# Attention steps beside the last own blocks, B projection between the column tiles of the weighed-x stage

## The chip, the cores and the metric

One Trainium2 chip; the same program runs on its 8 cores, each with its own 64 of the 512 tokens and no exchange between cores. Every core reads all weights. The metric is the device time in microseconds (us) of the slowest core, lower is better.

## The reference

One decoder block on x of 512 x 2048, all in float32. What matters here is its middle:

```python
proj = xn @ w_in                      # 14 pieces: qa, fa, ia, ga, qb, kc, vc, ks, vs, kw, vw, nsa_g, merge_a, merge_b
oa = hgrn2_mixer(qa, fa, ia, ga, lb)  # gated linear recurrence, 8 heads of 128
ya = (rms(oa) * a_norm_g * silu(ga)) @ w_proj_a
ob = nsa_mixer(qb, kc, vc, ks, vs, kw, vw, nsa_g, ...)  # 16 heads of 64: compressed, selected and window attention
yb = ob @ w_proj_b
mix = (sigmoid(merge_a) * ya + sigmoid(merge_b) * yb) @ w_out
h = x + rms_norm(mix); out = h + rms_norm(swiglu(rms_norm(h)))
```

With 512 tokens the selected and the window attention see all past tokens, so each is one dense masked softmax.

## The kernel before, in words

**The stream.** All weights come through one stream of 512 loads of 512 KB, called units here and numbered 0 to 511 in their order (`weight_stream`). SP issues them one after another (L426); each goes to a slot of a ring of SBUF buffers, and before SP issues a load into a slot it waits until TensorE has done the unit that was there before (`wait_unit`, L393), or, for a slot that joins the ring late, the unit in `freed_by`. So the transfers can run ahead of TensorE by as many units as the ring has slots, and SP, which is one queue in order, stops at the first load whose slot is not free. The ring has 9 slots at first; 16 more join when V's last unit is done (`X_FREE`, where x_hi and x_lo lay), 4 when I13 is done (`SCORES_FREE`), 1 with I15 (`VALUES_FREE`), 4 with I15 (`Y_FREE`): 34 at the end. The first loads into the late slots are unit 156 (after V7), 205 (after I13) and 212 (after I15).

**The stages.** Rounds C, F0, F1, K, V project all 512 tokens (each unit is split into a high and a low part by ScalarE, L1002, and VectorE, L1340, and multiplied three times); own blocks (qa, sg, ma, qb, mb, 8 units each) project the core's own 64 tokens and are spread between the rounds' units. An own unit is `own_whole`; a block's result leaves PSUM by ScalarE (`take_own`, L1029, semaphore `own_taken`), which TensorE waits for ahead of the next block, and is then turned by 8 small matmuls (`turn`) and copied by ScalarE (`take_turn`). After V come the end of mb2 and mb3, then the weighed-x stage: 8 units X (x by token) and 16 units I. `weigh_x(d)` is 12 matmuls of 128x512 that weigh x with the recurrence's attention for column tile d, ScalarE takes it out (`take_weighed`, L1104), `project` multiplies it with unit I d. Then pb0 to pb3 (B projection, 4 units each), pa0 to pa3 (A projection), o0 to o3, the FFN g, u, d.

**The attention steps.** There are 16 (8 head pairs, selected and window). Step k is spread over places of the stream (`STEP_AT`): `score(k)` is three matmuls into PSUM bank 6, VectorE takes the row maximum (L1455), ScalarE the exponent (L1062), VectorE scales the probabilities (L1461 to L1465). `turn_probs` transposes them (4 matmuls, L544) `TURN_LAG` places later, ScalarE copies them (L1112), `weigh_values` multiplies with the values `VALUE_LAG` places later, VectorE copies every second result to `ob` (L1624). `score(k)` waits for the exponent of step k-1, since there is one bank. In the kernel before the places are mb3 1 and 4, the two weigh_x under X 0, and I0 to I15; the own unit, or project and weigh_x, of a place come behind its step.

**Order.** Each engine's program walks the stream and, at each place, does what `side` puts there, in program order. ScalarE and VectorE split the unit that lies 5 places ahead (`SPLIT_AHEAD`), or at the place of the split unit but one before it, whichever is later (`splits_at`). `past` (112 small matmuls) stands at mb3 3, its eviction (`round_att`, `rest_att`) at mb3 5, the sigmoids of the merge gates at I15 (L1239, L1240, with two table loads), the normalisation of the A mixer's output at pb0 and pb1 (L1245 to L1655).

Of the kernel before, what the change touches and what calls it, by code (L numbers as in the profile page):

```python
# [21 lines left out]
F32 = mybir.dt.float32  # L22
# [44 lines left out]
)  # L67
AFTER_ROUNDS = "mb3"
ROUND_NAMES = [r[0] for r in ROUNDS]
# [3 lines left out]
OWN_BANK = {b: 4 - (n + 1) % 2 for n, b in enumerate(FILLERS)}  # L73
OWN_BLOCKS = [b for r in ROUNDS for b in r[1] if b[:2] != "w1"] + [AFTER_ROUNDS] + FILLERS
LATE = ["pa0", "pa1", "pa2", "pa3"]
# [13 lines left out]
def weight_stream():  # L89
    stream, rest = [], []  # L90
    for name, own, between in ROUNDS:
        rest += [(b, q) for b in own for q in range(n_units(b))]
        for q in range(8):
            stream.append((name, q))
            stream += rest[:between[q]]
            rest = rest[between[q]:]
    assert not rest
    stream += [(AFTER_ROUNDS, q) for q in range(8)]
    for q in range(8):
        stream += [("X", q), ("I", 2 * q), ("I", 2 * q + 1)]  # L100
    order = FILLERS + LATE + [f"o{j}" for j in range(4)]
    for j in range(FB):
        order += [f"g{j}", f"u{j}"]
    order += [f"d{j}" for j in range(4)]
    for b in order:
        stream += [(b, q) for q in range(n_units(b))]
    return stream
# [17 lines left out]
def turn_places():  # L125

    places = {}
    for n, b in enumerate(OWN_BLOCKS):
        end = AT[b, n_units(b) - 1]
        after = [s for s in STREAM[end + 1:] if s[0] in ROUND_NAMES]  # L130
        if b[:2] == "qb":

            places[after[1][0], after[1][1], 0] = b
        elif after:
            places[after[0][0], after[0][1], 1] = b
        elif b == AFTER_ROUNDS:
            places["I", 0, 0] = b
        else:
            places[(OWN_BLOCKS + LATE)[n + 1], 2, 0] = b
    return places  # L140


TURN_AT = turn_places()
TURN_LAG, VALUE_LAG = 1, 3
STEPS = 2 * PAIRS

STEP_AT = {place: n for n, place in enumerate([("mb3", 1), ("mb3", 4), ("X", 0), ("X", 0, 1)] + [("I", d) for d in range(DT)])}

PARTS = ["cmp0", "cmp1", "q"]

SPLIT_AT = {("V", 4): "k0", ("V", 5): "q", ("V", 6): "k1", ("V", 7): "k2", ("mb3", 0): "k3"}

DECAYED_AT, PARTS_AT, SIGMOID_AT = ("mb3", 3), ("mb3", 5), ("I", 15)

SPREAD_AT = [("o0", q, 0) for q in (4, 5, 6, 7)] + [("g3", q, 0) for q in (4, 5, 6, 7)]

X_FREE = ("V", 7)
SCORES_FREE, VALUES_FREE, Y_FREE = ("I", 13), ("I", 15), ("I", 15)

# [5 lines left out]
def hybrid_block(nc, w, x_t, x_tok, x_own, w_gate, vecs, consts, mask, rope_k, pe, w2, b2, g_post, g_postf, out):  # L165
    with ExitStack() as ctx:
# [11 lines left out]
        for reader, places in ((X_FREE, [48 + 4 * r for r in range(16)]),  # L178
                               (SCORES_FREE, [121, Z_AT + 44, Z_AT + 48, Z_AT + 68]),
                               (VALUES_FREE, [Z_AT + 74]), (Y_FREE, [0, 4, 8, 112])):  # L180
            handed_back[AT[reader]] = handed_back.get(AT[reader], []) + list(range(len(slot_at), len(slot_at) + len(places)))
            slot_at += places
        raw = [at(f"w_raw{r}", [P, UNIT], F32, kb) for r, kb in enumerate(slot_at)]

# [52 lines left out]
        def z(name, shape, dt, kb):  # L237
            return at(name, shape, dt, Z_AT + kb)
# [59 lines left out]

        YB = z("gated_b", [P, 4, 4, OWN], F32, 12)
        MS = z("merged", [P, DT, OWN], F32, 20)  # L300
# [16 lines left out]
        wg_in, mask_in_s = sem("wg_in"), sem("mask_landed")  # L317
        landed = [sem(f"unit_landed{r}") for r in range(RAW_BASE)] + x_in + [wg_in, mask_in_s]
        landed += [sem(f"unit_landed{r}") for r in range(len(landed), len(slot_at))]
        hi_ready, lo_ready, unit_done, bank_done = sem("hi_ready"), sem("lo_ready"), sem("unit_done"), sem("bank_done")  # L320
        even_done = sem("even_half_done")
        vec_in, con_in, cmp_in, kcs_in = (sem(n) for n in ("vec_in", "con_in", "cmp_in", "kcs_in"))
        half_summed = sem("half_summed")
# [11 lines left out]
        hidden_out, hidden_turned = sem("hidden_out"), sem("hidden_turned")  # L335
        kd_ready, kd_in, blocks_ready, gelu_done, w2_done, cmp_biased, crot_done, kc_ready, vct_done, vc_ready = (
            sem(n) for n in ("kd_ready", "kd_in", "blocks_ready", "gelu_done", "w2_done",
                             "cmp_biased", "crot_done", "kc_ready", "vct_done", "vc_ready"))
# [25 lines left out]
        slot_of, before, use_of = [], [], []  # L364
        last, uses = {}, {}
        ring = list(range(RAW_BASE))


        freed_by = {r: reader for reader, slots in handed_back.items() for r in slots}
        added = 0  # L370
        for u in range(len(STREAM)):

            slots = handed_back.pop(u - RAW_BASE - added, [])
            ring = slots + ring
            added += len(slots)

            r = ring.pop(0)
            ring.append(r)
            slot_of.append(r)
            before.append(last.get(r))  # L380
            uses[r] = uses.get(r, 1 if RAW_BASE <= r < RAW_BASE + 10 else 0) + 1
            use_of.append(uses[r])
            last[r] = u
# [60 lines left out]
        def _(pool):  # L444
# [39 lines left out]

            pool.wait_ge(o_ready, PAIRS)
            pool.dma_start(XR[:], x_own).then_inc(gp_in, 16)
            pool.dma_start(GP[0:1], g_post).then_inc(gp_in, 16)

            pool.wait_ge(late_taken, 4)
            pool.dma_start(GPF[0:1], g_postf).then_inc(gpf_in, 16)  # L490

        @block.tensor
        def _(pe_):
# [155 lines left out]
            def side(name, q, s):  # L649
# [84 lines left out]
                if here == (*DECAYED_AT, 0):  # L734
                    past()
                if here == ("pb1", 1, 0):

                    pe_.wait_ge(ot_ready, 1)
                    pe_.wait_ge(exp_done, STEPS)
                    for c in range(4):  # L740
                        o = nc.tensor.transpose(ps[:, 6, c * P:(c + 1) * P], OT[:, c * P:(c + 1) * P], ident)
                    o.then_inc(ot_turned, 1)
# [165 lines left out]
            for u, (name, q) in enumerate(STREAM):  # L908
                if name in ROUND_NAMES:
                    all_tokens(u, name, q)  # L910
                elif name in OWN_BLOCKS:
# [17 lines left out]
                elif name == "I":  # L929
                    side(name, q, 0)  # L930
                    project(u, q)
                    if q + 2 < DT:
                        weigh_x(q + 2)
                elif name in ("w1k", "w1v"):
                    hidden_cmp(u, ("w1k", "w1v").index(name), q)
                elif name in LATE:
                    n = LATE.index(name)
                    if name == "pa0" and q == 0:
                        pe_.wait_ge(oa_ready, 1)
                    if q == 0 and n >= 2:  # L940
                        pe_.wait_ge(late_out, n - 1)
                    own_whole(u, name, q, OAF, n % 2, 3)
                elif name[0] == "o":
# [44 lines left out]
        def _(act):  # L988
# [106 lines left out]
            def take_weighed(d):  # L1095
                if d % 2:
                    act.wait_ge(unit_done, AT["X", d // 2] + 1)
                else:
                    act.wait_ge(y_done, d // 2 + 1)
                if d < 2:  # L1100
                    wait_unit(act, AT[AFTER_ROUNDS, 7])
                else:
                    wait_unit(act, AT["I", d - 2])
                act_fn(YF[d % 2][:], ps[:, d % 2, :], ACT.Identity, scale=col(V_PRE, d)).then_inc(yf_ready, 1)  # L1104
# [39 lines left out]
            def side(name, q):  # L1144
# [77 lines left out]
                if here in SPLIT_AT:  # L1222
# [3 lines left out]
                    else:  # L1226
                        round_keys(int(what[1]))
                if here == PARTS_AT:
                    for c in range(NT):
                        round_att(c)  # L1230
                if here == ("X", 0):
# [4 lines left out]
                if here == SIGMOID_AT:  # L1236
# [4 lines left out]
                    load_root()  # L1241
                if here == ("pb0", 0):
                    wait_unit(act, AT["I", DT - 1])
                    for c in range(4):
                        act_fn(OSQ[:, c * P:(c + 1) * P], ps[:, 2, c * P:(c + 1) * P], ACT.Square, accum_out=ors[:, c:c + 1])  # L1245
                    act.drain()
                    act_fn(ors[:], ors[:], ACT.Sqrt, bias=eps[:, 0:1], scale=1.0 / P).then_inc(ostd_ready, 1)
# [81 lines left out]
        def _(dve):  # L1329
# [145 lines left out]
            def side(name, q):  # L1475
# [149 lines left out]
                if here in SPLIT_AT:  # L1625
# [9 lines left out]
                    else:  # L1635
# [215 lines left out]
```

## Time and profile before

| | us |
|---|---|
| median of 3 runs | 995.99 (994.82 to 996.82) |
| the profiled execution's own time | 991.45 |
| its span, slowest core (core 2) | 989.7 |
| spans of all cores | 982.3 to 989.7 |
| granted clock, mean of each core | 0.986 to 0.995 |
| TensorE busy on core 2 | 874.8 (88%) |
| bytes moved on core 2 | 277.36 MB, mean 280 GB/s |

Of the span, the chain of work that ended last is 44% TensorE and 38% DMA. Times in rows count from the span's start on core 2. A TensorE row of matmuls is pipelined: the cost of one piece of work is the time from its start to the start of the next. An own unit is 4 records (float32 matmuls are recorded as two each).

### The profile page before, as it was taken

To read this page: it belongs to the slowest core of one execution; us is meant where nothing else is said; L and a number is where in the kernel's file an instruction comes from. 1 tells how busy PE (TensorE), PEld (TensorE's weight loads), DVE (VectorE), ACT (ScalarE), POOL (GpSimd) and SP (SyncE) were. 2 spreads that over 40 slices of the span, in tenths; PEclk is the share of its full clock that TensorE was granted. 3 is DMA by queue.
4 is the path that set the end of the run, shared out by engine and by line. 5 is a ranking of instruction groups with operands and counts; after the bars stand their busy time and mean duration, and the time that the engine had idled before them with its cause. 6 is when DMAs were issued, how large, how long until landed. Compare 5 with 4: busy or idle time off the path is not lost.

```text
span 989.7 us, 11336 instructions; the slowest of 8 cores (982.3 to 989.7 us)
## 1 busy us (share of the span) xinstructions
PE 874.8 (88%) x4475; PEld 445.5 (45%) x4475; DVE 242.5 (25%) x417; ACT 206.3 (21%) x335; POOL 28.8 (3%) x29
## 2 busy tenths in 40 slices
PE   8999999999999999999999998787777777776765
PEld 6676875565666665777743343122221222111110
DVE  5756333323436425333111020000000000000001
ACT  4532432122232223433321230010000001000000
POOL 5400000000000000000000000000000000000000
PEclk9999999999999999999989999999999999999999
DMA  8967667898977679973499999999999999999995
GB/s 262 324 185 225 186 197 222 268 281 272 280 233 206 191 214 298 341 240 128 157 322 338 327 331 335 326 342 322 343 323 341 326 341 326 333 334 330 341 329 193
DMA packets 77572, 277.36 MB, mean 280 GB/s; under 512 B 8768, under 2 KB 8816, under 8 KB 77456
## 3 DMA queue, kind: packets, MB, share of 16 engines
q1 hardware_dynamic: 76800, 274.38, 86.0%
q0 software_dynamic: 720, 2.26, 0.9%
q8 instruction: 36, 0.59, 0.3%
q14 instruction: 16, 0.13, 0.0%
HBM read 275.03 MB, written 0.52 MB: 278 GB/s over the span
## 4 chain that ended last, share of the span: by engine, by line
PE 44%; DMA 38%; ACT 1%; DVE 1%; issue 0%; SPq 0%; DVEq 0%; ACTq 0%
PE ps L495 43%; DMA w_raw<-in_w 38%; PE ps L544 1%; DVE y L1739 0%; SPq L426 0%; ACT L993 0%; ACT L1239 0%; ACT junk L1137 0%; DVE o_by_token L1648 0%; ACT merge_gates_b L1240 0%; PE ps L723 0%; ACT w_hi L1002 0%; ACT o_sq L1245 0%; DVE att_lo L1472 0%; DVE h L1680 0%
## 5 line engine op out<-in xcount | busy, mean ns | idle before, releaser
L495 PE MATMUL ps<-w_raw,h_gained 128*64 128x512 f32 x704 | 186.2, 623 | 54.1 <-DMA w_raw<-in_w 52.7
L495 PE MATMUL ps<-w_raw,hidden 128*64 128x512 f32 x352 | 96.3, 626 | 39.5 <-DMA w_raw<-in_w 39.4
L495 PEld LDWEIGHTS ps<-w_raw,h_gained 128*64 128x64 f32 x704 | 38.7, 137 | 183.2 <-DMA w_raw<-in_w 141.9
L1340 DVE TENSOR_TENSOR w_lo<-w_raw,w_hi 128x1024 fp32r<-128x1024 f32 x56 | 72.0, 1287 | 170.3 <-ACT w_hi L1002 170.2
L495 PE MATMUL ps<-x_hi,w_hi 128*128 128x512 f32 x256 | 103.9, 410 | 4.0 <-ACT w_hi L1002 3.6
L495 PE MATMUL ps<-w_raw,own_x 128*64 128x512 f32 x448 | 105.0, 601 | 0.8 <-ACT own_out L1029 0.8
L495 PE MATMUL ps<-x_lo,w_hi 128*128 128x512 f32 x256 | 99.4, 393 | 0.0
L495 PE MATMUL ps<-x_hi,w_lo 128*128 128x512 f32 x256 | 99.4, 393 | 0.0
L1002 ACT ACTIVATE w_hi<-w_raw 128x1024 fp32r<-128x1024 f32 x56 | 59.2, 1057 | 160.6 <-DMA w_raw<-in_w 137.9
L495 PEld LDWEIGHTS ps<-w_raw,hidden 128*64 128x64 f32 x352 | 18.8, 136 | 115.0 <-DMA w_raw<-in_w 95.0
L1696 DVE TENSOR_SCALAR up_out<-ps,rstd_h 128x512 f32<-128x512 f32 x11 | 8.3, 751 | 219.5 <-PE ps L495 219.5
L495 PEld LDWEIGHTS ps<-x_hi,w_hi 128*128 128x128 f32 x256 | 48.3, 189 | 30.3 <-issue 16.4
L495 PEld LDWEIGHTS ps<-w_raw,own_x 128*64 128x64 f32 x448 | 28.6, 136 | 55.4 <-issue 53.6
L495 PEld LDWEIGHTS ps<-x_hi,w_lo 128*128 128x128 f32 x256 | 48.4, 189 | 10.8
L495 PEld LDWEIGHTS ps<-x_lo,w_hi 128*128 128x128 f32 x256 | 48.6, 190 | 8.9
L1294 ACT ACTIVATE own_out<-ps,rstd_h 128x512 f32<-128x512 f32 x11 | 7.6, 687 | 187.4 <-PE ps L495 187.4
L495 PEld LDWEIGHTS ps<-consts,own_out 128*128 128x128 f32 (+1 forms) x280 | 33.9, 189 | 18.7 <-issue 16.2
L495 PE MATMUL ps<-consts,own_out 128*128 128x64 f32 (+1 forms) x280 | 36.2, 274 | 0.0
L495 PE MATMUL ps<-w_raw,merged 128*64 128x512 f32 x128 | 31.3, 597 | 0.0
L1312 ACT ACTIVATE own_out<-ps 128x512 f32<-128x512 f32 x4 | 2.4, 597 | 131.1 <-PE ps L495 131.1
L1717 DVE TENSOR_TENSOR y<-ps,g_postf 64x512 f32<-64x512 f32 x4 | 2.7, 682 | 103.0 <-ACT junk L1137 103.0
L495 PE MATMUL ps<-att_hi,w_hi 128*128 128x512 f32 x64 | 26.9, 420 | 1.2 <-DVE att_lo L1472 1.2
(284 smaller groups left out, 856.8 us busy)
## 6 DMA issues: line engine op xcount, KB each, us to landing
w_raw<-in_w SPq DMA_DIRECT2D x504, 512.0 KB, 18.3
x_in<-in_x_t SPq DMA_DIRECT2D x8, 512.0 KB, 13.5
w_raw<-in_x_tok SPq DMA_DIRECT2D x8, 512.0 KB, 18.5
cmp_in_k<-cmp_in_k POOLq DMA_DIRECT2D x2, 256.0 KB, 5.2
cmp_in_v<-cmp_in_v POOLq DMA_DIRECT2D x2, 256.0 KB, 8.0
rope_k<-in_rope_k POOLq DMA_DIRECT2D x1, 512.0 KB, 6.6
x_own<-in_x_own POOLq DMA_DIRECT2D x1, 512.0 KB, 9.4
out<-y SPq DMA_DIRECT2D x4, 128.0 KB, 2.3
```

The source lines that it names most:

```text
L495: return nc.tensor.matmul(o, l, r, start=start, stop=stop, skip_group_check=True)
L544: o = nc.tensor.transpose(ps[:, 5, c * P:(c + 1) * P], PB[k % 3][:, c * P:(c + 1) * P], ident)
L1002: act_fn(whi[n % SPLIT_RING][:], raw[r][:], ACT.Copy).then_inc(hi_ready, 1)
L1294: act_fn(og[j % 2][:], ps[:, 4 * (j % 2), :], ACT.Identity, scale=rh[:]).then_inc(gate_out, 1)
L1312: act_fn(ob[j % 2][:], ps[:, j % 2, :], ACT.Copy).then_inc(d_out, 1)
L1340: tt(low[r][:], raw[r][:], whi[p][:].bitcast(F32), SUB).then_inc(lo_ready, 1)
L1696: ts(ou[j % 2][:], ps[:, 4 * (j % 2) + 1, :], rh[:], None, MUL).then_inc(up_out, 1)
L1717: tt(Y[:, j * T:(j + 1) * T], ps[0:OWN, 2 + j % 2, :], GPF[:, j * T:(j + 1) * T], MUL).then_inc(d_gained, 1)
```

## The change

The V round carries two own units after each V unit (mb0, mb1) in place of up to four; mb2 and mb3 follow V7 whole. The 16 steps stand at mb1 6, mb1 7, mb2 0 to 7 and mb3 0 to 5, with lags 2 and 4 (before 1 and 3), so that their last values are weighed under X 0. `past` moves to mb2 2, its eviction to mb2 4 to 7 one token tile each, the sigmoids to I1. In the stage of X and I, one unit of pb0, pb1, pb2 follows each of I0 to I11, and weigh_x(d+2) moves behind it. 11 slots (where keys, probabilities and the rest of attention lay) join the ring when X0 is done; six of them take one unit each and leave again, since x_own, g_post, h and scratch lie there later. The loads of x_own and g_post on POOL wait for the units in four of those. Unit 185 is the first load into the 11 slots; the first into the 4 slots freed by I15 is unit 225. The A mixer's normalisation moves to I15, pb3 0 and pa0 0.

```diff
-    ("V", ("mb0", "mb1", "mb2"), (2, 3, 3, 2, 3, 3, 4, 4)),
+    ("V", ("mb0", "mb1"), (2, 2, 2, 2, 2, 2, 2, 2)),
-AFTER_ROUNDS = "mb3"
+AFTER_ROUNDS = ["mb2", "mb3"]
...
-    stream += [(AFTER_ROUNDS, q) for q in range(8)]
-    for q in range(8):
-        stream += [("X", q), ("I", 2 * q), ("I", 2 * q + 1)]
-    order = FILLERS + LATE + [f"o{j}" for j in range(4)]
+    stream += [(b, q) for b in AFTER_ROUNDS for q in range(8)]
+    for d in range(DT):
+        if d % 2 == 0:
+            stream.append(("X", d // 2))
+        stream.append(("I", d))
+        if d < 12:
+            stream.append((FILLERS[d // 4], d % 4))
+    order = FILLERS[3:] + LATE + [f"o{j}" for j in range(4)]
...
-TURN_LAG, VALUE_LAG = 1, 3
+TURN_LAG, VALUE_LAG = 2, 4
-STEP_AT = {place: n for n, place in enumerate([("mb3", 1), ("mb3", 4), ("X", 0), ("X", 0, 1)] + [("I", d) for d in range(DT)])}
+STEP_AT = {place: n for n, place in enumerate(
+    [("mb1", 6), ("mb1", 7)] + [(b, q) for b in AFTER_ROUNDS for q in range(8)] + [("X", 0), ("X", 0, 1)])}
...
-DECAYED_AT, PARTS_AT, SIGMOID_AT = ("mb3", 3), ("mb3", 5), ("I", 15)
+DECAYED_AT, SIGMOID_AT = ("mb2", 2), ("I", 1)
+PARTS_AT = [("mb2", 4), ("mb2", 5), ("mb2", 6), ("mb2", 7)]
...
-SCORES_FREE, VALUES_FREE, Y_FREE = ("I", 13), ("I", 15), ("I", 15)
+HEADS_FREE, Y_FREE = ("X", 0), ("I", 15)
...
-                               (SCORES_FREE, [121, Z_AT + 44, Z_AT + 48, Z_AT + 68]),
-                               (VALUES_FREE, [Z_AT + 74]), (Y_FREE, [0, 4, 8, 112])):
+                               (HEADS_FREE, [Z_AT + kb for kb in (28, 32, 36, 40, 52, 56)] + [121] + [Z_AT + kb for kb in (44, 48, 68, 72)]),
+                               (Y_FREE, [0, 4, 8, 112])):
...
+        once = [slot_at.index(Z_AT + kb) for kb in (28, 32, 36, 40, 52, 56)]
...
-            slots = handed_back.pop(u - RAW_BASE - added, [])
-            ring = slots + ring
-            added += len(slots)
-
+            for reader in [v for v in handed_back if v <= u - len(ring)]:
+                ring = handed_back.pop(reader) + ring
             r = ring.pop(0)
-            ring.append(r)
+            if r not in once:
+                ring.append(r)
...
-            pool.wait_ge(o_ready, PAIRS)
+            for r in once[0:4]:
+                wait_unit(pool, last[r])
             pool.dma_start(XR[:], x_own).then_inc(gp_in, 16)
...
                         own_whole(u, name, q, OBF, OWN_BANK[name], 3)
+                        d = 4 * FILLERS.index(name) + q
+                        if d < 12:
+                            weigh_x(d + 2)
...
-                    if q + 2 < DT:
+                    if q >= 12 and q + 2 < DT:
                         weigh_x(q + 2)
...
-                if here == ("pb0", 0):
+                if here == ("I", DT - 1):
                     wait_unit(act, AT["I", DT - 1])
...
-                if here == ("pb0", 1):
+                if here == ("pb3", 0):
                     dve.wait_ge(ostd_ready, 1)
...
-                if here == ("pb1", 1):
+                if here == ("pa0", 0):
                     dve.wait_ge(ot_turned, 1)
```

## Rows read from the trace of the kernel before

**Rows 1.** The page's part 2: GB/s that the DMA engines moved, 40 equal slices

```profile
GB/s 262 324 185 225 186 197 222 268 281 272 280 233 206 191 214 298 341 240 128 157 322 338 327 331 335 326 342 322 343 323 341 326 341 326 333 334 330 341 329 193
```

**Rows 2.** The chain of waits in order of time: start us, us, what

```profile
584.14 19.97 DMA w_raw<-in_w
...
961.79 17.87 DMA w_raw<-in_w
```

**Rows 3.** Windows: busy time of each engine, then granted clock, DMA share, GB/s

```profile
375.00:405.00 30.00, 27.96 (x240) 16.06 (x236) 15.02 (x28) 13.41 (x25) 0.00 (x0) 1.00 0.95 311
...
436.00:487.00 51.00, 51.00 (x456) 37.57 (x457) 15.14 (x37) 18.93 (x34) 0.00 (x0) 1.00 0.39 133
...
520.00:980.00 460.00, 365.21 (x1520) 104.38 (x1518) 26.18 (x50) 34.62 (x71) 0.49 (x1) 0.99 0.99 331
497.00:507.00 10.00, 8.18 (x28) 3.65 (x28) 2.69 (x7) 1.87 (x6) 0.00 (x0) 0.67 1.00 313
```

**Rows 4.** Timeline of TensorE, end of the I stage: start us, us, what, idle before

```profile
487.50 0.51 PE L495 MATMUL ps<-att_hi,w_hi 128*128 128x512 f32 x1
...
490.98 1.92 PE L495 MATMUL ps<-w_raw,weighed_x 128*64 128x128 f32 x32
```

**Rows 5.** Timeline of TensorE, from V's last unit to I0

```profile
374.67 3.65 PE L495 MATMUL ps<-w_raw,own_x 128*64 128x512 f32 x16
379.14 1.08 PE L495 MATMUL ps<-w_raw,own_x 128*64 128x512 f32 x4 [0.82 <-ACT own_out L1029]
380.16 0.39 PE L495 MATMUL ps<-mask_bf,ident_bf 128*128 128x512 bf16 x1
...
382.14 1.10 PE L495 MATMUL ps<-consts,own_out 128*128 128x64 f32 x8
...
396.54 0.47 PE L495 MATMUL ps<-att_hi,w_hi 128*128 128x512 f32 x1 [1.22 <-DVE att_lo L1472]
...
406.83 0.66 PE L544 MATMUL ps<-consts,probs 128*128 128x128 f32 x4 [0.54 <-ACT merge_gates_b L1049]
```

**Rows 6.** Timeline of TensorE, one place of the I stage

```profile
474.50 0.69 PE L495 MATMUL ps<-probs_t,values 128*64 128x64 f32 x16
475.12 0.65 PE L544 MATMUL ps<-consts,probs 128*128 128x128 f32 x4
475.61 0.38 PE L495 MATMUL ps<-mask_bf,ident_bf 128*128 128x512 bf16 x1
...
476.57 1.09 PE L495 MATMUL ps<-w_raw,weighed_x 128*64 128x128 f32 x16
477.60 0.50 PE L495 MATMUL ps<-att_hi,w_hi 128*128 128x512 f32 x1
```

**Rows 7.** Timeline of VectorE: keys behind V7, then one step's softmax

```profile
376.38 0.69 DVE L1639 TENSOR_TENSOR keys_lo_over_hi<-keys,keys_lo_over_hi 64x512 fp32r<-64x512 f32 x1
...
408.40 0.69 DVE L1455 TENSOR_REDUCE negmax<-ps 128x1 f32<-128x512 f32 x1 [0.64 <-PE ps L495]
...
409.94 0.16 DVE L1461 RECIPROCAL rsum<-expsum 128x1 f32<-128x1 f32 x1 [0.84 <-ACT probs L1062]
...
410.42 0.49 DVE L1465 TENSOR_SCALAR probs<-probs,rsum 128x512 f32<-128x512 f32 x1
```

**Rows 8.** Timeline of ScalarE and VectorE: a unit's split, and the sigmoids

```profile
404.88 0.69 ACT L1104 ACTIVATE weighed_x<-ps,vecs 128x512 f32<-128x512 f32 x1 [0.88 <-PE ps L495]
405.46 1.05 ACT L1002 ACTIVATE w_hi<-w_raw 128x1024 fp32r<-128x1024 f32 x1
...
406.54 1.23 DVE L1340 TENSOR_TENSOR w_lo<-w_raw,w_hi 128x1024 fp32r<-128x1024 f32 x1 [2.13 <-ACT w_hi L1002]
...
491.33 1.28 ACT L1239 ACT_TABLE_LOAD   x1
...
495.94 0.20 ACT L993 ACTIVATE root_warm<-zero 128x1 f32<-128x1 f32 x1
```

**Rows 9.** The page's part 6: the load of x_own, KB, us to landing

```profile
x_own<-in_x_own POOLq DMA_DIRECT2D x1, 512.0 KB, 9.4
```

More of the change, by code:

```diff
@@ L73 @@
 OWN_BANK = {b: 4 - (n + 1) % 2 for n, b in enumerate(FILLERS)}
-OWN_BLOCKS = [b for r in ROUNDS for b in r[1] if b[:2] != "w1"] + [AFTER_ROUNDS] + FILLERS
+OWN_BLOCKS = [b for r in ROUNDS for b in r[1] if b[:2] != "w1"] + AFTER_ROUNDS + FILLERS
 LATE = ["pa0", "pa1", "pa2", "pa3"]
@@ L135, in turn_places @@
             places[after[0][0], after[0][1], 1] = b
-        elif b == AFTER_ROUNDS:
+        elif b == AFTER_ROUNDS[-1]:
             places["I", 0, 0] = b
@@ L143 @@
 TURN_AT = turn_places()
-TURN_LAG, VALUE_LAG = 1, 3
+TURN_LAG, VALUE_LAG = 2, 4
 STEPS = 2 * PAIRS
-STEP_AT = {place: n for n, place in enumerate([("mb3", 1), ("mb3", 4), ("X", 0), ("X", 0, 1)] + [("I", d) for d in range(DT)])}
+STEP_AT = {place: n for n, place in enumerate(
+    [("mb1", 6), ("mb1", 7)] + [(b, q) for b in AFTER_ROUNDS for q in range(8)] + [("X", 0), ("X", 0, 1)])}
 PARTS = ["cmp0", "cmp1", "q"]
-SPLIT_AT = {("V", 4): "k0", ("V", 5): "q", ("V", 6): "k1", ("V", 7): "k2", ("mb3", 0): "k3"}
-DECAYED_AT, PARTS_AT, SIGMOID_AT = ("mb3", 3), ("mb3", 5), ("I", 15)
+SPLIT_AT = {("V", 4): "k0", ("V", 5): "q", ("V", 6): "k1", ("V", 7): "k2", ("mb2", 0): "k3"}
+DECAYED_AT, SIGMOID_AT = ("mb2", 2), ("I", 1)
+PARTS_AT = [("mb2", 4), ("mb2", 5), ("mb2", 6), ("mb2", 7)]
 SPREAD_AT = [("o0", q, 0) for q in (4, 5, 6, 7)] + [("g3", q, 0) for q in (4, 5, 6, 7)]
 X_FREE = ("V", 7)
-SCORES_FREE, VALUES_FREE, Y_FREE = ("I", 13), ("I", 15), ("I", 15)
+HEADS_FREE, Y_FREE = ("X", 0), ("I", 15)
 V_PRE, V_PREF, V_AN, V_L0, V_L1, V_B1K, V_B1V, V_N = 0, 16, 32, 40, 48, 56, 58, 60
@@ L178, in hybrid_block @@
         for reader, places in ((X_FREE, [48 + 4 * r for r in range(16)]),
-                               (SCORES_FREE, [121, Z_AT + 44, Z_AT + 48, Z_AT + 68]),
-                               (VALUES_FREE, [Z_AT + 74]), (Y_FREE, [0, 4, 8, 112])):
-            handed_back[AT[reader]] = handed_back.get(AT[reader], []) + list(range(len(slot_at), len(slot_at) + len(places)))
+                               (HEADS_FREE, [Z_AT + kb for kb in (28, 32, 36, 40, 52, 56)] + [121] + [Z_AT + kb for kb in (44, 48, 68, 72)]),
+                               (Y_FREE, [0, 4, 8, 112])):
+            handed_back[AT[reader]] = list(range(len(slot_at), len(slot_at) + len(places)))
             slot_at += places
+        once = [slot_at.index(Z_AT + kb) for kb in (28, 32, 36, 40, 52, 56)]
         raw = [at(f"w_raw{r}", [P, UNIT], F32, kb) for r, kb in enumerate(slot_at)]
@@ L297, in hybrid_block @@
         OBF = z("ob", [P, PAIRS, OWN], F32, 66)
-        YB = z("gated_b", [P, 4, 4, OWN], F32, 12)
+        YB = z("gated_b", [P, 4, 4, OWN], F32, 4)
         MS = z("merged", [P, DT, OWN], F32, 20)
@@ L317, in hybrid_block @@
         wg_in, mask_in_s = sem("wg_in"), sem("mask_landed")
-        landed = [sem(f"unit_landed{r}") for r in range(RAW_BASE)] + x_in + [wg_in, mask_in_s]
+        vec_in, con_in, cmp_in, kcs_in, kd_in = (sem(n) for n in ("vec_in", "con_in", "cmp_in", "kcs_in", "kd_in"))
+        small_loads = [(s, 1) for s in x_in] + [(wg_in, 1), (mask_in_s, 1), (vec_in, 1), (con_in, 1)]
+        landed = [sem(f"unit_landed{r}") for r in range(RAW_BASE)] + [s for s, loads in small_loads]
         landed += [sem(f"unit_landed{r}") for r in range(len(landed), len(slot_at))]
@@ L321, in hybrid_block @@
         even_done = sem("even_half_done")
-        vec_in, con_in, cmp_in, kcs_in = (sem(n) for n in ("vec_in", "con_in", "cmp_in", "kcs_in"))
         half_summed = sem("half_summed")
@@ L335, in hybrid_block @@
         hidden_out, hidden_turned = sem("hidden_out"), sem("hidden_turned")
-        kd_ready, kd_in, blocks_ready, gelu_done, w2_done, cmp_biased, crot_done, kc_ready, vct_done, vc_ready = (
-            sem(n) for n in ("kd_ready", "kd_in", "blocks_ready", "gelu_done", "w2_done",
+        kd_ready, blocks_ready, gelu_done, w2_done, cmp_biased, crot_done, kc_ready, vct_done, vc_ready = (
+            sem(n) for n in ("kd_ready", "blocks_ready", "gelu_done", "w2_done",
                              "cmp_biased", "crot_done", "kc_ready", "vct_done", "vc_ready"))
@@ L364, in hybrid_block @@
         slot_of, before, use_of = [], [], []
-        last, uses = {}, {}
+        last, uses = {}, {RAW_BASE + n: loads for n, (s, loads) in enumerate(small_loads)}
         ring = list(range(RAW_BASE))
         freed_by = {r: reader for reader, slots in handed_back.items() for r in slots}
-        added = 0
         for u in range(len(STREAM)):
-            slots = handed_back.pop(u - RAW_BASE - added, [])
-            ring = slots + ring
-            added += len(slots)
+            for reader in [v for v in handed_back if v <= u - len(ring)]:
+                ring = handed_back.pop(reader) + ring
             r = ring.pop(0)
-            ring.append(r)
+            if r not in once:
+                ring.append(r)
             slot_of.append(r)
             before.append(last.get(r))
-            uses[r] = uses.get(r, 1 if RAW_BASE <= r < RAW_BASE + 10 else 0) + 1
+            uses[r] = uses.get(r, 0) + 1
             use_of.append(uses[r])
@@ L483, in _ @@
             pool.dma_start(kcs[:], rope_k).then_inc(kcs_in, 16)
-            pool.wait_ge(o_ready, PAIRS)
+            for r in once[0:4]:
+                wait_unit(pool, last[r])
             pool.dma_start(XR[:], x_own).then_inc(gp_in, 16)
             pool.dma_start(GP[0:1], g_post).then_inc(gp_in, 16)
-            pool.wait_ge(late_taken, 4)
+            pool.wait_ge(m_ready, 4)
             pool.dma_start(GPF[0:1], g_postf).then_inc(gpf_in, 16)
@@ L735, in side @@
                     past()
-                if here == ("pb1", 1, 0):
+                if here == ("pa0", 0, 0):
                     pe_.wait_ge(ot_ready, 1)
@@ L938, in _ @@
                     if name == "pa0" and q == 0:
+                        side(name, 0, 0)
                         pe_.wait_ge(oa_ready, 1)
@@ L941, in _ @@
                         pe_.wait_ge(late_out, n - 1)
-                    own_whole(u, name, q, OAF, n % 2, 3)
+                    own_whole(u, "first" if (name, q) == ("pa0", 0) else name, q, OAF, n % 2, 3)
                 elif name[0] == "o":
@@ L1100, in take_weighed @@
                 if d < 2:
-                    wait_unit(act, AT[AFTER_ROUNDS, 7])
+                    wait_unit(act, AT[AFTER_ROUNDS[-1], 7])
                 else:
@@ L1227, in side @@
                         round_keys(int(what[1]))
-                if here == PARTS_AT:
-                    for c in range(NT):
-                        round_att(c)
+                if here in PARTS_AT:
+                    round_att(PARTS_AT.index(here))
                 if here == ("X", 0):
@@ L1639, in side @@
                         tt(KS[1][kv][0:DH], Kb[DH:P, kv, :], KS[1][kv][DH:P].bitcast(F32), SUB).then_inc(ks_ready, 1)
-                if here == PARTS_AT:
-                    for c in range(NT):
-                        rest_att(c)
-                if here == ("pb0", 1):
+                if here in PARTS_AT:
+                    rest_att(PARTS_AT.index(here))
+                if here == ("pb3", 0):
                     dve.wait_ge(ostd_ready, 1)
```

## The prediction

> **What bounds the kernel now.** I read the slices first: DMA moves 320 to 340 GB/s from slice 20 (495 us) on, and 128 and 157 GB/s in slices 18 and 19 [rows 1]. The chain of waits says the same from the other side: from 584 us to the last load's landing at 961.79 + 17.87 = 979.66 us it is almost only transfers of units [rows 2]. So the end is set by how many units are still to be moved once the transfers run without a stop, and time is lost only where they stand still. The windows show where: from 436 to 487 us the DMA share is 0.39 at 133 GB/s while TensorE is busy all of the 51 us; from 520 to 980 it is 0.99 at 331 GB/s [rows 3]. The 436 to 487 stretch alone lost 51 x (331 - 133)/331 = 30 us of transfers. The reason is in the ring: with 25 slots SP stops until TensorE, in the I stage, finishes a unit; the load of unit 205 waits for I13, whose project ends at 487.5 us, and I15 ends at 490.98 + 1.92 = 492.9 [rows 4]. From I13 on 307 units (205 to 511) land in 979.7 - 487.5 = 492.2 us. At 331 GB/s one unit of 524,288 bytes takes 1.584 us, 307 take 486.3; 5.9 us remain for the first landing and for x_own, 512 KB more on the same engines [rows 9].
>
> **What the end hangs on afterwards.** Count the slots of the new ring. At V7 it has 9 + 16 = 25, at X0 11 more, of which six serve once: 30 stay. Units 150 to 165 go out at V7. Units 166 to 184 wait for the units from mb1's end on, so one goes out for each attention place that TensorE finishes. Units 185 to 195 go out at X0. 196 to 220 follow the I stage, which now frees 2.5 units a tile in place of 1.5. But 221 waits for I12 (unit 191), since the six once-only slots have left, and 225 for I15 (unit 195). So there are two standstills, one before X0 and one before I15, and **the end follows I15**: 287 units (225 to 511) instead of 307 from I13. That is 20 x 1.584 = 31.7 us less than 492.2, or 460.5 us from I15 to the last landing. The load of x_own, which fell into the saturated stretch, now waits for units 185 to 188 and falls into the second standstill: another 1.6 us off (between 0, if it misses it, and the 5.9 us above), so 458.9 us. The break-even for I15 is 979.7 - 458.9 = 520.8 us.
>
> The HBM Reference page of the Trainium skill (opening table) gives about 358 GB/s for each core of a pair; the trace disagrees with 331, and I stay with that. By the page 20 units would be worth 29.3 us, and the sum below would come out 2.4 us later.
>
> **When I15 ends, step by step.** Before: 492.9. All of the score, turn, value, past, weigh and project work lies before I15 in both kernels and cancels; so does the eviction of `past`. What is added or taken away on TensorE:
> - Twelve units of pb0 to pb2 come ahead of I15. An own unit in a row costs 3.65/4 = 0.91 us, one between other matmuls 380.16 - 379.14 = 1.02 [rows 5]. 12 x 1.02 = 12.2. The turns of pb0 and pb1 come too, 2 x 1.10 = 2.2 [rows 5].
> - The own units of the last blocks now stand one by one between steps: 14 of them cost 0.1 more, 1.4.
> - The stalls of before in this stretch go: 0.82, 1.22, 0.54 [rows 5], -2.6.
> - V7 itself ends earlier (six own units and a turn move behind it), which only shifts work. 492.9 + 12.2 + 2.2 + 1.4 - 2.6 = **506.1**.
>
> New stalls:
> - Step 0 starts right behind V7, while VectorE still takes out the values and rounds keys until 376.38 + 0.69 - 374.67 = 2.4 us behind V7 [rows 5, 7]. Maximum to exponent takes 409.94 - 408.40 = 1.54 [rows 7]; score 1 can start 3.9 us behind V7, TensorE has 0.96 + 1.02 of work: 2.0 idle.
> - Before mb2 and mb3 TensorE waits for the block's eviction, 0.82 each [rows 5]; the exponent of that place is queued behind it on ScalarE, and the next score behind the exponent, and the turns share one bank: 1.7 more, an estimate from the order (0 to 4). Together 3.3.
> - The sigmoids at I1. On ScalarE they stand between the eviction of weigh_x(3) and the split of X2; weigh_x(4) needs X2. From the end of weigh_x(3): eviction 0.1 + 0.6, sigmoids with their table loads 491.33 to 496.14 = 4.8, split 405.46 to 407.77 = 2.3 [rows 8]: 7.8. TensorE meanwhile has project, 477.60 - 476.57 = 1.03 [rows 6], and an own unit, 1.02. It idles **5.8**. Before, X2 was split at I0, tiles ahead; now its place comes only two units ahead of its use.
> - At X3 and X5 the same order without sigmoids but with a block's eviction ahead (0.6): 0.7 + 0.6 + 2.3 - 2.05 = 1.55 each, 3.1. At X4 and X6 a turn of 1.1 covers the rest.
> Sum 2.0 + 3.3 + 5.8 + 3.1 = 14.2; I15 at 520.3.
> - The clock. Behind an idle stretch of 1.8 us at 497 us the granted clock fell to 0.67 over 497 to 507, a stretch at the lower level, 1.2 GHz, that costs 3.3 us of TensorE's time [rows 3]. Behind 5.8 us of idle I expect one more; I take half, 1.7 (0 to 3.3). I15 at **522.0**.
>
> The other moves cost nothing while their cover holds. The A mixer's normalisation at I15, pb3 and pa0 leaves TensorE some 2 us idle, but units lie in stock by then and transfers are saturated. POOL's wait delays only x_own and g_post, which o0 needs much later. The loads of units in the I stage land long before their use.
>
> **Sum.** 522.0 + 458.9 = 980.9 against 979.7: 1.2 us later, and what follows the last landing is unchanged. The profiled execution takes 991.45 (its span and about 2 us around it); the median of the runs is 4.5 us above that, and I carry the difference over: 995.99 + 1.2 = **997.2 us**. A measurement of this kernel tells about 0.2%, 2 us, from no change: forecast no change.
>
> **Rivals.**
> (a) Slower: the softmax loop paces the attention stage. A place costs TensorE 1.02 for the own unit, 0.96 for the score, 0.49 for the turn and 0.62 for the values, 3.1 us [rows 5, 6]. VectorE's loop from maximum to scaled probabilities is 410.91 - 408.40 = 2.5 [rows 7]; score to exponent and back is 0.96 + 0.1 + 1.54 = 2.6. It decides once it exceeds 3.1: four places have the eviction of the recurrence's attention on both engines besides, others the split of X0 or the last keys (1.23 [rows 8] and more). At 0.4 us a place over 16 places, 6.4 us: 1003.6. For it: everything is in order on each engine. Against: 0.5 us of margin. Chance 0.32.
> (b) Slower too: the clock. Rows show 1.00 from 375 to 405 us, where steps 0 to 2 with their transposes stand beside own blocks or weigh_x [rows 3]. If stretches at 1.2 GHz came in the attention stage, three of them at 3.3 us would give 997.2 + 9.9 = 1007. Page TensorE: Matmul & The Clock Gate of the Trainium skill, Part 4: PE-mode transpose, says that transposes do not count as activity for the full clock in the way of other matmuls, which speaks against moving them away from weigh_x; by that rule this rival comes, the trace so far disagrees with 1.00. Chance 0.04.
> (c) Faster: the wait for X2 is covered, so neither 5.8 nor 1.7 is paid: 997.2 - 7.5 = 989.7. For it: only ScalarE's order makes it, and a stock of work on TensorE's queue would hide it; against: weigh_x(4) stands next in that queue. Chance 0.21.
> (d) The ring does not do what I read, and the second standstill is missing: 327 units (185 on) from X0's end, which is I15's 522.0 less 12 tiles of 1.03 + 1.02 + 2.9 (weigh_x: 490.98 - 487.50 less the values' 0.62 [rows 4, 6]), the last four tiles' 9.8, three turns 3.3, stalls and clock 10.6: 438.9. 438.9 + 327 x 1.584 + 5.9 = 962.8, 16.9 us before 979.7: 979.1. Chance 0.05.
>
> **How the numbers follow.** Forecast (no change) 0.38, (a) 0.32, (b) 0.04, (c) 0.21, (d) 0.05. Faster 0.26, same 0.38, slower 0.36. The likeliest case's own range is 995 to 999; the range has to reach to (c) and (a): 989 to 1004. (b), (d) and the far ends of (a) are left out.
>
> **What would show it.** In the profile of the changed kernel: DMA share well under 1 in two stretches, one until X0 ends near 439 us, one before I15, with TensorE busy in both, in place of 436 to 487; 287 units behind I15; TensorE idle about 5.8 us once near 455 us with w_lo as its releaser, and a granted clock of 0.5 behind it; x_own issued in the second standstill. (a) is right if a place in mb2 and mb3 takes 3.6 us with idle time before scores; (d) if the DMA share is about 1 from X0 on. I am wrong altogether if the last landing does not come some 459 us behind I15.

## The result, and the profile after

The change made the kernel slower: 1018.92 us median against 995.40, a ratio of 1.0227 (95% interval 1.0213 to 1.0240). One of the four executions of the changed kernel, 1090.81 us with the cores of one die at a granted clock of 0.79 to 0.81, counts in the median and not in the ratio. Forecast was no change, 997.2 us, with a range to 1004. The profiled execution took 1018.39 us, its span is 1016.6 us on core 6, so rows below are of core 6 where those of before were of core 2.

The page's part 2, granted clock in tenths and moved GB/s in 40 slices (25.4 us each), as in [rows 1]:

```profile
PEclk9999999999999989788999999999999999999999
...
GB/s 279 309 182 223 178 219 216 272 264 290 252 255 168 155 229 325 171 125 218 339 201 222 337 322 337 323 336 325 332 331 328 331 316 343 326 339 324 341 324 205
```

Where before had one hole of DMA in slices 18 and 19, there are two now, in slices 16 to 18 and 20 to 21, as the ring's count said. What the forecast did not have stands in the clock's line: 8, 9, 7, 8, 8 in slices 14 to 18 (356 to 483 us), where before has 9 in each:

```profile
PEclk9999999999999999999989999999999999999999
```

The chain of waits at its end, as in [rows 2]:

```profile
651.47 19.21 DMA w_raw<-in_w
...
990.23 16.36 DMA w_raw<-in_w
```

Again transfers alone set the end; the last unit lands at 990.23 + 16.36 = 1006.6 us, 26.9 later than before. Windows, as in [rows 3]:

```profile
368.00:374.00 6.00, 4.02 (x18) 2.01 (x16) 4.92 (x9) 0.78 (x2) 0.00 (x0) 1.00 0.51 156
374.00:395.00 21.00, 19.36 (x188) 10.99 (x186) 7.88 (x20) 7.01 (x15) 0.00 (x0) 0.76 0.97 308
395.00:415.00 20.00, 16.25 (x134) 9.31 (x135) 8.03 (x21) 7.21 (x15) 0.00 (x0) 0.91 0.88 309
415.00:435.00 20.00, 15.97 (x124) 9.21 (x120) 7.78 (x21) 8.55 (x18) 0.00 (x0) 0.83 0.30 104
435.00:455.00 20.00, 15.70 (x122) 8.43 (x121) 6.19 (x17) 4.78 (x12) 0.00 (x0) 0.83 0.36 126
...
474.00:480.00 6.00, 0.60 (x4) 0.00 (x0) 0.70 (x1) 5.22 (x6) 0.00 (x0) 0.72 1.06 301
480.00:491.00 11.00, 10.42 (x62) 7.50 (x64) 0.52 (x1) 1.86 (x4) 0.00 (x0) 0.84 0.95 315
...
560.00:1005.00 445.00, 355.52 (x1490) 103.18 (x1486) 24.83 (x47) 33.99 (x70) 0.49 (x1) 0.99 1.00 330
```

From 368 to 455 us, the attention stage, TensorE is idle for 15.7 of 87 us and from 374 us on has a granted clock of 0.76 to 0.91, while DMA has room from 415 us on. Who makes it idle, TensorE's waits from 366 to 460 us, longest first (in total, times, longest):

```profile
PE ps L503 <- DVE ob L1635: 12.1, 6, 3.2
PE ps L503 <- ACT probs L1074: 2.0, 1, 2.0
PE ps L552 <- ACT own_out L1041: 0.8, 1, 0.8
```

The second and third were in the sum. The first was not. One such wait in the timeline of TensorE and VectorE:

```profile
395.00 0.46 PE L503 MATMUL ps<-probs_t,values 128*64 128x64 f32 x9 [0.81 <-issue]
...
396.84 1.08 PE L503 MATMUL ps<-w_raw,own_x 128*64 128x512 f32 x4
396.95 0.69 DVE L1466 TENSOR_REDUCE negmax<-ps 128x1 f32<-128x512 f32 x1 [5.20 <-PE ps L503]
398.48 0.16 DVE L1472 RECIPROCAL rsum<-expsum 128x1 f32<-128x1 f32 x1 [0.84 <-ACT probs L1074]
...
398.96 0.48 DVE L1476 TENSOR_SCALAR probs<-probs,rsum 128x512 f32<-128x512 f32 x1
399.36 0.22 DVE L1635 COPY ob<-ps 128x64 f32<-128x64 f32 x1
399.72 0.33 PE L503 MATMUL ps<-probs_cmp_t,v_cmp 32*64 32x64 f32 x4 [1.80 <-DVE ob L1635]
...
404.98 1.08 PE L503 MATMUL ps<-w_raw,own_x 128*64 128x512 f32 x4
```

TensorE has its own unit behind the score and is done with it at 397.9. The next thing in its program is `weigh_values` of a new head pair, which writes PSUM bank 7 and so waits until VectorE has copied the pair before it out (`o_ready`). That pair was finished at 395.5, but in VectorE's program the copy (L1635) stands behind the maximum and the scaling of the same place, and the scaling waits for ScalarE's exponent. So at six places, every second one, TensorE waits for the rest of a softmax. In the kernel before the program has the same order, and its trace shows no wait for the copy from 366 to 500 us: project and 2.9 us of weigh_x stood behind the score and outlasted the softmax [rows 4, 6, 7].

The rest of the path, from the timeline of TensorE: where V7 ends and score 0 starts, X2's wait, where X0 has ended, and the last two projects:

```profile
369.70 0.39 PE L503 MATMUL ps<-mask_bf,ident_bf 128*128 128x512 bf16 x1
...
462.02 1.00 PE L503 MATMUL ps<-consts,own_out 128*128 128x64 f32 x8
...
480.58 0.79 PE L503 MATMUL ps<-att_hi,w_hi 128*128 128x512 f32 x1 [5.97 <-DVE w_lo L1351]
...
542.30 2.03 PE L503 MATMUL ps<-w_raw,weighed_x 128*64 128x128 f32 x32
```

Against the prediction's sum (in brackets): V7 ends at 369.7 (about 368.2, which the prediction doesn't state: 374.67 less its prices for the six own units and the turn that move, 6 x 0.9 + 1.1); V7 to the end of X0 takes 92.3 us (438.9 - 368.2 = 70.7); X0 to I15, at 544.3, takes 82.3 (83.1); I15 to the last landing takes 462.3 (458.9). Of the 25.7 us that the last landing came later than summed, 21.6 arose between V7 and X0.

### The profile page after: what moved, and what is told of

Its sections match the earlier page's. It is cut to its first block, busy times and chain, and to the rows that moved or that the text cites. A ratio compares the mean times of both kernels' runs of the same rounds, so it can differ in the third digit from the quotient of the medians.

```text
span 1016.6 us, 11328 instructions; the slowest of 8 cores (1007.4 to 1016.6 us)
## 1 busy us (share of the span) xinstructions
PE 883.8 (87%) x4475; PEld 451.7 (44%) x4475; DVE 243.2 (24%) x417; ACT 206.0 (20%) x335; POOL 28.4 (3%) x29
## 3 DMA queue, kind: packets, MB, share of 16 engines
q1 hardware_dynamic: 76800, 274.38, 83.1%
## 4 chain that ended last, share of the span: by engine, by line
DMA 34%; PE 24%; DVE 2%; ACT 2%; issue 1%; DVEq 0%; SPq 0%; ACTq 0%
DMA w_raw<-in_w 34%; PE ps L503 23%; PE ps L552 1%; ACT probs L1074 0%; DVE w_lo L1351 0%; DVE negmax L1466 0%; ACT w_hi L1014 0%; DVE y L1749 0%; ACT own_out L1041 0%; DVE probs L1476 0%; DVE ob L1635 0%; DVE rsum L1472 0%; ACT L1005 0%; ACT L1250 0%; DVE rsum L1474 0%
## 5 line engine op out<-in xcount | busy, mean ns | idle before, releaser
L503 PE MATMUL ps<-w_raw,h_gained 128*64 128x512 f32 x704 | 183.6, 624 | 48.7 <-DMA w_raw<-in_w 47.3
L1351 DVE TENSOR_TENSOR w_lo<-w_raw,w_hi 128x1024 fp32r<-128x1024 f32 x56 | 73.7, 1317 | 200.6 <-ACT w_hi L1014 200.4
L503 PE MATMUL ps<-w_raw,own_x 128*64 128x512 f32 x448 | 111.2, 621 | 0.0
L503 PEld LDWEIGHTS ps<-x_hi,w_hi 128*128 128x128 f32 x256 | 48.4, 189 | 30.3 <-issue 15.9
L503 PEld LDWEIGHTS ps<-x_hi,w_lo 128*128 128x128 f32 x256 | 48.4, 189 | 10.7
```

What stands on the lines that cost most here:

```text
L503: return nc.tensor.matmul(o, l, r, start=start, stop=stop, skip_group_check=True)
L1351: tt(low[r][:], raw[r][:], whi[p][:].bitcast(F32), SUB).then_inc(lo_ready, 1)
```

## The experiments

All ratios are against the kernel before, timed beside each run; the changed kernel stands at 1.0227. The stage times are means over the 8 cores of the profiled execution, from the issue times of the first loads that wait for V7, X0 and I15 and the landing of unit 511. Time at half clock is the sum of the records with a granted clock of 0.5 that begin from 365 to 560 us, mean over the cores.

| kernel | ratio (95%) | V7 to X0 | X0 to I15 | I15 to last landing | at half clock |
|---|---|---|---|---|---|
| changed | 1.0227 (1.0213 to 1.0240) | 91.3 | 82.9 | 461.2 | 31.1 |
| e1_copy_first | 1.0056 (1.0037 to 1.0074) | 73.2 | 82.9 | 458.7 | 14.1 |
| e2_split_early | 1.0124 (1.0103 to 1.0144) | 91.4 | 71.4 | 460.1 | 26.5 |
| e3_all_three | 0.9976 (0.9965 to 0.9987) | 76.1 | 71.4 | 459.1 | 19.6 |
| e4_warm | 1.0213 (1.0194 to 1.0232) | 88.2 | 82.6 | 459.9 | 22.6 |
| e5_tuned | 0.9940 (0.9924 to 0.9957) | 72.6 | 71.4 | 459.2 | 14.9 |
| e6_tuned_warm | 0.9905 (0.9887 to 0.9922) | 70.8 | 71.4 | 459.4 | 10.7 |
| e7_tuned_proj_back | 1.0002 (0.9991 to 1.0013) | 73.6 | 58.7 | 479.3 | 9.4 |
| e8_tuned_late_slots | 0.9949 (0.9930 to 0.9968) | 72.3 | 71.3 | 460.2 | 12.8 |

**The copy ahead of the softmax.**

```diff
+                        if 0 <= k - VALUE_LAG < STEPS and (k - VALUE_LAG) % 2:
+                            ...
+                            dve.tensor_copy(OBF[:, hp, :], ps[:, 7, 0:OWN]).then_inc(o_ready, 1)
                         if k < STEPS:
                             maxima(k)
                             weigh(k)
-                        if 0 <= k - VALUE_LAG < STEPS and (k - VALUE_LAG) % 2:
-                            ...
-                            dve.tensor_copy(OBF[:, hp, :], ps[:, 7, 0:OWN]).then_inc(o_ready, 1)
```

> VectorE's copy of a finished head pair into ob stands ahead of the maximum of its place in place of behind the scaling. Theory A (the values of every second step wait for that copy, which stands behind the softmax of its place; the idle time this makes is also what lowers TensorE's clock in the attention stage): the 12 us of waits on the copy go, the granted clock from 374 to 455 us goes back from 0.76 to 0.91 to near 1.0, X0 ends some 20 us earlier, the time falls by about 20 us to 998. Theory B (the clock is low there because transposes and thin matmuls stand beside own blocks, whatever the waits): the waits go but the clock stays near 0.85; the time falls by about 10 us, to 1008.

TensorE's waits of this kernel, 366 to 460 us, and its windows:

```profile
PE ps L503 <- ACT probs L1074: 3.1, 2, 2.0
PE ps L503 <- ACT own_out L1041: 0.8, 1, 0.8
PE ps L552 <- ACT own_out L1041: 0.8, 1, 0.8
```

```profile
368.00:395.00 27.00, 23.97 (x221) 13.89 (x219) 13.09 (x29) 8.20 (x18) 0.00 (x0) 0.87 0.85 271
395.00:415.00 20.00, 18.31 (x172) 10.02 (x171) 11.66 (x28) 11.04 (x24) 0.00 (x0) 1.00 1.01 354
415.00:435.00 20.00, 19.63 (x181) 11.15 (x183) 10.06 (x28) 8.71 (x20) 0.00 (x0) 1.00 0.51 165
```

The waits on the copy are gone and, with the same matmuls and transposes in the same order, the granted clock is 1.00 from 395 to 435 us. V7 to X0 fell by 18 us, the ratio by 0.017, some 17 us. That is theory A with its number nearly met, not B. The clock still falls at the stage's start, behind the 2.0 us that TensorE waits for the first exponent.

**The split of X further ahead.**

```diff
-    return [n for n, v in enumerate(SPLIT_UNITS) if n >= 2 and u == max(v - SPLIT_AHEAD, SPLIT_UNITS[n - 2])]
+    return [n for n, v in enumerate(SPLIT_UNITS)
+            if n >= 2 and u == max(v - (8 if STREAM[v][0] == "X" else SPLIT_AHEAD), SPLIT_UNITS[n - 2])]
```

> The X units alone are split 8 places ahead in place of 5, so that X2 is split ahead of the sigmoids and X3 to X6 ahead of the evictions. The three waits of TensorE for w_lo (9.1 us, one of 6.0) go, and with the 6.0 the stretch at half clock from 476.7 to 483.5. If the end follows I15 (both theories), the time falls by 9 to 12 us, to some 1008; if the waits in the I stage lie in the shade of the second standstill of the transfers, it falls by less than 2.

X0 to I15 fell from 82.9 to 71.4 us and the ratio by 0.0103, some 10 us: the end follows I15, and nearly all that the three waits for w_lo and the half clock behind them took lay on the way to it.

**Both, and the sigmoids at I14.**

```diff
-DECAYED_AT, SIGMOID_AT = ("mb2", 2), ("I", 1)
+DECAYED_AT, SIGMOID_AT = ("mb2", 2), ("I", 14)
```

> Copy first, X split 8 ahead, and the sigmoids at I14 in place of I1. Theory A: 20 + 11 us less, some 988, under the kernel before. Theory B: 10 + 10 less, some 999, still above it.

0.9976, some 25 us under the changed kernel, where theory A had said 31. X0 to I15 is 71.4 us with the sigmoids at I14 as it was without, so their move shows nothing there. V7 to X0 is 76.1 us, 3 more than with the first edit alone, and windows show a second stretch of low clock, with a wait of TensorE in it:

```profile
395.00:409.00 14.00, 13.18 (x119) 7.16 (x117) 7.97 (x21) 8.71 (x18) 0.00 (x0) 1.00 0.97 320
409.00:427.00 18.00, 15.79 (x98) 8.62 (x97) 7.98 (x18) 6.11 (x13) 0.00 (x0) 0.72 0.31 96
427.00:445.00 18.00, 17.91 (x171) 11.40 (x168) 5.72 (x16) 6.83 (x13) 0.00 (x0) 1.00 0.47 151
```

```profile
413.52 0.38 PE L504 MATMUL ps<-mask_bf,ident_bf 128*128 128x512 bf16 x1 [2.08 <-ACT probs L1075]
```

With 8 places ahead the split of X0 had moved to mb3 0, where ScalarE and VectorE also take out mb2; the wait for an exponent there is 2.1 us, where the first experiment has 1.1. The miss led to the fifth run.

**The waits left, but filled.**

```diff
+                    if 4 <= hp <= 6:
+                        pe_.wait_ge(past_lo, NT)
+                        keep_warm(0, 7)
                     pe_.wait_ge(o_ready, hp)
```

> The changed kernel with 7 matmuls of ones (128x128, into PSUM bank 0, read by nobody) in front of the wait for the copy at mb3 2, 4 and 6, and nowhere else. The copy's wait stays where it was, filled with work. Theory A: the granted clock from mb3 2 to X0 (some 430 to 460 us) is near 1.0 while it stays at 0.76 to 0.91 in the mb2 part; X0 ends some 3 to 5 us earlier, the time falls by 3 to 5 us. Theory B: the clock stays near 0.83 in both parts and the time does not fall.

```profile
374.00:395.00 21.00, 19.60 (x200) 11.70 (x199) 7.38 (x18) 7.04 (x16) 0.00 (x0) 0.77 1.01 313
395.00:415.00 20.00, 16.25 (x119) 8.94 (x117) 8.16 (x21) 7.17 (x15) 0.00 (x0) 0.83 0.84 297
415.00:425.00 10.00, 6.80 (x53) 3.32 (x54) 4.63 (x11) 4.49 (x9) 0.00 (x0) 0.83 0.20 68
425.00:435.00 10.00, 10.00 (x87) 6.74 (x87) 3.25 (x10) 4.18 (x9) 0.00 (x0) 1.00 0.37 109
435.00:455.00 20.00, 19.35 (x175) 12.50 (x175) 7.28 (x17) 6.63 (x13) 0.00 (x0) 1.00 0.48 156
```

One execution holds both cases: where the waits are idle (to 425 us) the clock is 0.77 to 0.83, where matmuls of ones fill them it is 1.00. So here the low clock goes with the idle waits and not with the steps' work. V7 to X0 fell by 3.1 us as expected; the time by 0.0014 of before, 1.4 us, less than the 3 to 5 forecast and inside the two intervals' overlap, so that the whole time falls is not shown.

**X0 and X1 split as in the changed kernel, the rest 8 ahead; then the first wait filled.** The first of these two is the third run with one line altered; the second, and the two experiments after it, each alter one thing in the first.

```diff
-            if n >= 2 and u == max(v - (8 if STREAM[v][0] == "X" else SPLIT_AHEAD), SPLIT_UNITS[n - 2])]
+            if n >= 2 and u == max(v - (8 if STREAM[v][0] == "X" and STREAM[v][1] >= 2 else SPLIT_AHEAD), SPLIT_UNITS[n - 2])]
```

> As the run with all three edits, but X0 and X1 are split 5 places ahead as in the changed kernel, and only X2 to X7 8 ahead. The theory (idle places in the attention stage lower the clock behind them) says that the split of X0 at mb3 0, beside the block's eviction, made the second stretch at half clock (411 to 425 us) of that run: that stretch goes, V7 to X0 takes some 73 us in place of 76.1, the time falls by 3 us, to 0.994 to 0.995 of before. If the stretch stays, the split has nothing to do with it.

0.9940, V7 to X0 72.6 us; no core has half clock between 395 and 500 us, where five of eight had it in the third run. The early split of X0 was the cause there; X1's, at mb3 5, came after the stretch.

```diff
             def score(k):
                 hp, b = k // 2, k % 2
+                if k == 1:
+                    pe_.wait_ge(turn_taken, turns[0])
+                    keep_warm(5, 8)
```

> The run before this one, with 8 matmuls of ones into PSUM bank 5, read by nobody, ahead of score 1 (at mb1 7), where TensorE idles 2.0 us for the first exponent. The theory says that this idle time, not the work, lowers the clock at 370 to 380 us: the stretch goes, V7 to X0 takes 69 to 71 us (70.7 was the prediction's sum at the full clock), the time falls by 2 to 4 us more, to about 0.991. The rival, that the mix of work lowers it: no change.

Windows of the run without and the run with the 8 matmuls, the slowest core of each:

```profile
366.00:372.00 6.00, 4.02 (x13) 1.27 (x11) 4.07 (x8) 0.78 (x2) 0.00 (x0) 0.84 0.84 240
372.00:395.00 23.00, 22.07 (x229) 13.09 (x229) 8.78 (x23) 8.39 (x18) 0.00 (x0) 0.82 0.99 323
395.00:435.00 40.00, 37.94 (x353) 21.50 (x351) 20.46 (x53) 20.83 (x42) 0.00 (x0) 1.00 0.69 232
```

```profile
366.00:372.00 6.00, 6.00 (x27) 3.73 (x26) 3.92 (x6) 0.00 (x0) 0.00 (x0) 1.00 0.56 169
372.00:395.00 23.00, 21.77 (x249) 13.93 (x248) 10.53 (x28) 9.06 (x20) 0.00 (x0) 1.00 0.98 313
395.00:435.00 40.00, 37.94 (x352) 21.45 (x351) 20.34 (x53) 20.92 (x42) 0.00 (x0) 1.00 0.79 274
```

With the wait filled no core has half clock between V7 and X0, and the stage takes 70.8 us, 1.8 less than with the wait empty; the prediction's sum at the full clock is 70.7. The ratio is 0.9905, the fastest version here, about 9 us under the kernel before and 32 under the changed one.

**One part undone: the B projection back behind I15.**

```diff
-        if d < 12:
-            stream.append((FILLERS[d // 4], d % 4))
-    order = FILLERS[3:] + LATE + [f"o{j}" for j in range(4)]
+    order = FILLERS + LATE + [f"o{j}" for j in range(4)]
...
-                        d = 4 * FILLERS.index(name) + q
-                        if d < 12:
-                            weigh_x(d + 2)
...
-                    if q >= 12 and q + 2 < DT:
+                    if q + 2 < DT:
```

> The first run of these four with the B projection back behind I15 (one part of the change undone). I15 comes 14 us earlier for the 12 units and 2 turns, but the load of unit 205 and on wait for what the I stage frees, as before: from the ring's count the last landing comes 4 to 6 us later than with the B projection inside, ratio about 0.999. If the end simply follows I15, it would be 14 us less, 0.980.

I15 comes 12.7 us earlier in the stage, yet the last landing comes 20.1 us further behind it, since by the ring's count 299 units are then left in place of 287 (12 x 1.584 = 19.0 us): 1.0002 against 0.9940, some 6 us slower, as that count said. So the interleaving itself is worth 0.006, because more units are done, and more slots free, by I15.

**One part late: attention's slots join at I8.**

```diff
-HEADS_FREE, Y_FREE = ("X", 0), ("I", 15)
+HEADS_FREE, Y_FREE = ("I", 8), ("I", 15)
```

> The first run of these four with the 11 slots of attention joining the ring at I8 in place of X0 (first load into them: unit 206). From the ring's count nothing is lost, since the end follows I15 and the early loads only wait later: within 1 us of the first run. If the slots' early joining is what the change gains by, the transfers stand still longer and the time rises by some 8 us.

0.9949 against 0.9940, the intervals overlapping: no difference that can be told. Windows of the run with the slots at X0 (core 3), then of this one (core 6):

```profile
438.00:470.00 32.00, 32.00 (x211) 22.20 (x209) 3.67 (x3) 7.83 (x11) 0.00 (x0) 1.00 0.89 279
...
510.00:515.00 5.00, 5.00 (x50) 3.30 (x50) 0.00 (x0) 4.90 (x5) 0.00 (x0) 1.00 0.63 209
```

```profile
438.00:470.00 32.00, 32.00 (x228) 22.66 (x227) 3.90 (x4) 9.00 (x13) 0.00 (x0) 1.00 0.65 211
...
510.00:515.00 5.00, 5.00 (x35) 3.59 (x33) 0.00 (x0) 0.69 (x1) 0.00 (x0) 1.00 1.02 309
```

The early joining of the slots moves the standstill from one place to the other.

## Why the prediction was wrong

The frame held. The end follows I15, and 458.9 us from there to the last landing was 458.7 to 461.2 in the kernels with the new ring and the B projection inside; why it is 461.2 in the changed kernel and 458.7 in the first experiment is open. V7 ended within 2 us of what the prediction's prices give. X0 to I15 was 82.9 us against 83.1, the wait for X2 5.97 against 5.8 and all three waits for w_lo 9.1 (for L1351, 366 to 545 us) against 8.9; the first exponent's wait 1.98 against 2.0. The load of x_own lands in 4.5 us where it took 9.4 [rows 9], outside the saturated stretch as argued. The evictions of mb1 and mb2 with what queues behind them were put at 3.3 us; the changed kernel has one wait of 0.8, and the first experiment 2.7 on core 6 (two of 0.8 and one of 1.1 for an exponent), so most of it came once the copy's waits no longer stood before it.

**The step that failed** is the sentence that all the score, turn and value work "lies before I15 in both kernels and cancels". The work cancels, a wait in it does not. `weigh_values` of every new head pair waits for VectorE's copy of the pair before, and the copy stands behind the softmax of its place. What hid it was weigh_x, which the change takes from beside the steps; the prediction asked of every moved step how long it is, and not what its waits had been covered by. Rival (a) went past it closely: it compared the loops' lengths, 2.5 and 2.6 us, with a place's 3.1, as if TensorE could work through the whole loop, when at every second place it has only the own unit's 1.0 us to do before it needs the loop's end. Two places took 8.1 us (from the own unit at 396.84 to that at 404.98), and the idle time stands before values, not before scores as (a) has it. The waits took 12.1 us on core 6, and the first experiment, which moves the copy alone, takes them away.

**The second failed term** is the clock, sized at one stretch, 1.7 us. That stretch came as put, behind the wait for X2: 11 x (1 - 0.84) = 1.8 us. But the changed kernel had 31.1 us at 1.2 GHz a core, most of it in the attention stage. Over that stage, V7 to X0, mean over the cores, TensorE is idle for 15.9 us, against the 5.3 (2.0 and 3.3) in the prediction's sum, and busy for 75.4; in the sixth experiment, with no half clock there, it is busy for 67.1, 2.05 of them the useless matmuls. So the clock cost some 10 us of the stage: 70.7 + 10.6 + 10.4 is within 0.4 of the 91.3 measured. Of the 18 us that the first experiment gave back there, 10.6 were idle time and 7.4 clock. Most of the low clock followed from the first failure: half clock between V7 and X0 fell from 24.3 to 7.7 us a core when the copy's waits went. The rest stood at the stage's start, behind the first exponent's wait, which the sum has as idle time alone. Rival (b) put low clock in this stage at a chance of 0.04, and not for the reason that the runs show. It leaned on the Trainium skill's page TensorE: Matmul & The Clock Gate, Part 4: PE-mode transpose, by which transposes do not count as busy in the way of other matmuls. With all 16 steps' transposes where they were, the clock was 1.00 once the idle places were gone or filled, so in these runs the transposes do not hold it down.

The prediction also set 331 GB/s against the Trainium skill's page HBM Reference (opening table), which gives about 358 GB/s for each core of a pair. The long stretch of transfers has 330 in the changed kernel; the first experiment reaches 354 in one window of 20 us and doesn't hold it.

The rivals on the faster side were not reached by the change as it is. Rival (c), the wait for X2 covered, was put at 7.5 us; the second experiment took away all three waits for w_lo at once and gave about 10, so (c)'s own share was not run. Rival (d) is out: the second standstill is there (slices 20 and 21), and the eighth experiment shows it trading with the first.

How much of the attention stage's loss is idle time and how much the clock is split only by sums of records, not by a run that has the one without the other over the whole stage; for the mb3 part the fourth experiment shows the clock back while the waits stay, and for the first wait the sixth. Between I15 and the A projection several cores of the tuned versions show half clock again (515 to 555 us); by then transfers are saturated, and it was not tried whether that costs anything.

## What to carry to other kernels

Before a step is moved away from a long piece of work, list every wait in it, not only its own length, and for each wait what stands between it and its release on the releasing engine's queue; cover that was free in the old place has a price in the new one. A cheap hand-over (a copy that frees a buffer) belongs ahead of the long, waiting work in its engine's order. An idle place on TensorE in a stage that sets the end counted twice here, once as itself and once in the clock behind it.

## What the hardware showed that was not expected

With idle places of 0.8 to 3.2 us, one at every second attention place, the granted clock was 0.76 to 0.91 over 80 us; with three of them filled with matmuls of ones it was 1.00 there, in the same execution in which it was 0.77 to 0.83 where they stayed empty. In the tuned versions one idle wait of 2.0 us at the stage's start cost 1.8 us of the stage (72.6 against 70.8) beyond itself, in the clock behind it: filled, the wait is as long, 2.05 us, and the clock stays at 1.00.
